# Two blocks of the conditioning product move from TensorE to VectorE, and a softmax scaling moves one step earlier

## What was changed

```diff
-        ADDED = {3: (48, 52), 8: (112, 116), 9: (128, 132), 10: (124,), 11: (120,)}
-        TAKEN = [0, 1, 3, 2, 4, 5, 8, 6, 9, 7, 10, 11]
-        BANK = {u: ADA_BANK[u in (1, 3, 5, 7, 8, 10)] for u in range(12)}
+        ADDED = {3: (48, 52), 6: (112, 116), 7: (128, 132), 8: (174, 178), 9: (174, 178), 10: (124,), 11: (120,)}
+        BESIDE_UNITS = (8, 9)
+        TAKEN = [0, 1, 3, 2, 4, 6, 5, 7, 8, 9, 10, 11]
+        BANK = {u: ADA_BANK[u in (1, 3, 6, 7, 8, 9, 10)] for u in range(12)}
...
+        BESIDE_STEPS = [n + 9 if n < 16 else n + 16 for n in range(32)]
...
-            (plan["lanes0"], range(KT * 4, KT * 8), (136, 140, 144, 148, 152, 156, 124, 120), range(3, 32, 2), 4,
-             range(KT * 8, KT * 10), (160, 164, 198), [6 + n * 22 // 32 for n in range(32)], {19: 8, 29: 9}),
+            (plan["lanes0"], range(KT * 4, KT * 6), (136, 140, 144, 148, 152, 156, 124, 120), range(3, 28, 3), 4,
+             range(KT * 6, KT * 8), (160, 164, 198), [6 + n * 22 // 32 for n in range(32)], {18: 6, 30: 7}),
+            (plan["beside0"], range(0), (), (27, 50), 0,
+             range(KT * 8, KT * 10), (182, 186), BESIDE_STEPS, {27: 8, 50: 9}),
...
+        freed_after = {a: 6 if a // KT in BESIDE_UNITS else 7 for a in every_block}
...
         def ada_total_pe(pe, u):
             pe.wait_ge(ada_added, ada_count[KT * u + KT - 1])
 
             pe.wait_ge(ada_evac, bank_free(u))
+            if u in BESIDE_UNITS:
+
+                pe.wait_ge(o_copied, 16 * (u - 7))
...
                     nc.vector.scalar_tensor_tensor(small[:, sm:sm + 2], small[:, sm + 4:sm + 6], -1.0, inv_q[:, 8 * qt + 2 * h:8 * qt + 2 * h + 2],
                                                    ALU.mult, ALU.mult).then_inc(sc_bias, 1)
+                    if gr["added"] is not None:
+                        ada_dve(dve, gr["added"] + s, (0,))
                     dve.wait_ge(sc_exp, 2 * n + 2)
...
                     nc.vector.scalar_tensor_tensor(a_sb[:, n % 2, 0:nk * P], e_sb[:, n % 2, 0, 0:nk * P], small[:, sm + 6:sm + 7], e1,
                                                    ALU.mult, ALU.add).then_inc(a_ready, 1)
+                    if gr["added"] is not None:
+                        ada_dve(dve, gr["added"] + s, (1,))
...
+                if l == 0 and step == POOL_AT[l] + 2:
+
+                    pool.wait_ge(ada_used, total_count[9][0])
+                    for k in range(XT):
+                        pool.dma_start(x_sb[:, k, :], t["x"][0, k * P:(k + 1) * P, :]).then_inc(x_loaded, 16)
...
         def wout_start_dve(dve, l):
+            if l == 0:
+
+                dve.wait_ge(x_loaded, 64)
...
                 nc.vector.tensor_scalar(small[:, sm:sm + 2], small[:, sm + 4:sm + 6], -X_SCALE, None, ALU.mult).then_inc(x_bias, 1)
-                yield
                 dve.wait_ge(x_exp, 2 * h + 2)
                 link(nc.vector.reciprocal(small[:, sm + 6:sm + 8], small[:, sm + 2:sm + 4]))
                 nc.vector.tensor_tensor(xe[:], xe[:], small[:, sm + 6:sm + 8].unsqueeze(2).to_broadcast([P, XT, SEQ]), ALU.mult).then_inc(x_p, 1)
+                yield
                 yield
```

More of the change, by code:

```diff
@@ L404, in build_program @@
                 g, j = piece_of(part, step)
-                g.ada_added.setdefault(j, []).append(a)
-            for lo, hi, step in zip([0] + ends, ends, group_steps):
+                if a // KT not in BESIDE_UNITS:
+                    g.ada_added.setdefault(j, []).append(a)
+            events = list(zip([0] + ends, ends, group_steps)) + [(len(todo), len(todo), s) for s in totals if s not in group_steps]
+            for lo, hi, step in sorted(events, key=lambda e: e[2]):
                 g, j = piece_of(part, step)
@@ L433, in build_program @@
         LANES0, LANES1 = plan["lanes0"][0].piece0, plan["lanes1"][0].piece0
-        opens = {1: 1, 2: 2, 3: 2, 4: 3, KT * 3: 13, KT * 3 + 1: 13, KT * 8: LANES0 + 4, KT * 8 + 1: LANES0 + 4, KT * 8 + 2: LANES0 + 4}
+        opens = {1: 1, 2: 2, 3: 2, 4: 3, KT * 3: 13, KT * 3 + 1: 13, KT * 6: LANES0 + 4, KT * 6 + 1: LANES0 + 4, KT * 6 + 2: LANES0 + 4}
         opens.update({KT * 4 + n: LANES0 + 7 for n in range(8)})
         opens.update({KT * 10 + n: LANES1 - 8 for n in range(4)})
+        opens.update({KT * 8 + n: plan["beside0"][0].piece0 + 4 for n in range(2)})
         ada_asked, pending = {}, every_block
+        freed_after = {a: 6 if a // KT in BESIDE_UNITS else 7 for a in every_block}
         for k in range(LANES1 + 3 * KT):
-            ada_asked[k] = [a for a in pending if max(ada_step[ada_prior[a]] + 7 if a in ada_prior else 0, opens.get(a, 0)) <= k]
+            ada_asked[k] = [a for a in pending if max(ada_step[ada_prior[a]] + freed_after[a] if a in ada_prior else 0, opens.get(a, 0)) <= k]
             pending = [a for a in pending if a not in ada_asked[k]]
@@ L443, in bank_free @@
         def bank_free(u):
-            users = [v for v in (0, 1, 2, 3, 4, 5, 6, 8, 7, 9, 10, 11) if BANK[v] == BANK[u]]
+            users = [v for v in (0, 1, 2, 3, 4, 6, 5, 7, 8, 9, 10, 11) if BANK[v] == BANK[u]]
             n = users.index(u)
@@ L541, in ada_pe, with ada_dve @@
             mm.then_inc(ada_used, 1)
-        def ada_dve(dve, a):
+        def ada_dve(dve, a, rows=(0, 1)):
             u, kt = divmod(a, KT)
-            if kt == 0:
-                wait_all(dve, {3: [(turn_T, 4 * XT), (nrm_ssq, XT)], 8: [(xt_T, 16)], 9: [(ring_used, LANES0 + RING)],
+            if kt == 0 and 0 in rows:
+                wait_all(dve, {3: [(turn_T, 4 * XT), (nrm_ssq, XT)], 6: [(xt_T, 16)], 7: [(ring_used, LANES0 + RING)],
+                               8: [(xt_T, 16)], 9: [(ada_used, total_count[8][0])],
                                10: evacuated(WOUT_CTX), 11: [(mod_T, 4)]}[u])
-            dve.wait_ge(ada_landed[ada_slot[a]], ada_landings[a])
-            if ada_count[a] > 1:
-                dve.wait_ge(ada_added, ada_count[a] - 1)
+            if 0 in rows:
+                dve.wait_ge(ada_landed[ada_slot[a]], ada_landings[a])
+                if ada_count[a] > 1:
+                    dve.wait_ge(ada_added, ada_count[a] - 1)
             for r, kb in enumerate(ADDED[u]):
+                if r not in rows:
+                    continue
                 if kt == 0:
@@ L557, in ada_dve @@
                                                          ALU.mult, ALU.add)
-            ins.then_inc(ada_added, 1)
+            if len(ADDED[u]) - 1 in rows:
+                ins.then_inc(ada_added, 1)
         def ada_total_pe(pe, u):
@@ L1244, in group_pe @@
                         pe.wait_ge(o_copied, n - 2)
+                    if s == 2 and n == 18:
+                        pe.wait_ge(ada_evac, 9)
                     for b in range(nk):
@@ L1374, in close_pe @@
                 if step == POOL_AT[l]:
+                    if l == 0:
+                        pe.wait_ge(ada_evac, 10)
                     pooling_pe(pe, 2 * l)
@@ L2631, in build_program @@
                 units_ = [(h, qt, 0 if qt < XT else 2, 4 if qt < XT else 2) for h in range(4) for qt in range(4 if l == 0 else 2)]
-                gr = dict(ada=(10, 12)[l], idle=0 if hg else 2, rest=0 if hg else (3, 4)[l], preps=preps, units=units_, m0=m, n0=n, c0=c0, closings=2 if l == 0 else 1, loads=[], evacs=[])
+                gr = dict(ada=(8, 12)[l], added=KT * (8 + hg) if l == 0 else None, idle=0 if hg else 2, rest=0 if hg else (3, 4)[l], preps=preps, units=units_, m0=m, n0=n, c0=c0, closings=2 if l == 0 else 1, loads=[], evacs=[])
                 for k, (tt, has_q) in enumerate(preps):
@@ L2665, in first_pool @@
             first = plan["lanes0"][2] if l == 0 else plan["lanes1"][1]
-            rows_ready = [(ada_used, max(total_count[u][0] for u in (7, 9, 11)[:2 + l]))] + stored_by(first)
+            rows_ready = [(ada_used, max(total_count[u][0] for u in ((5, 7), (9, 11))[l]))] + stored_by(first)
             following = (attn[l][1], stored_by(plan[f"beside{l}"][1 - l]))
```

10 lines of the change are left out of this document (6 added, 4 removed).

## The program it belongs to

```
def adaln_params(cond, w_ada, b_ada):
    mod = jax.nn.silu(cond) @ w_ada + b_ada          # w_ada[l]: 2048 x 6144
    shift, scale, gate = jnp.split(mod, 3, axis=-1)
...
h = rms_norm(x, norm_w) * (1 + scale) + shift        # per layer; hc from ctx in the same way
p = h @ w_in                                         # 2048 x 6144
a = softmax(q0 k0) - lam * softmax(q1 k1); o = a @ v # 8 heads, 64 + 64 wide
x_new = x + gate * (merged branches @ w_out)
...
p = softmax(q @ k.T * scale); o = p @ v              # cross-attention, 4 heads of 512, 256 memory rows
```

## The kernel as it stood

| what | value |
|---|---|
| median of 3 runs | 3476.8 us |
| the profiled execution | 3478.74 us, of it 3477.0 us span of the core |
| PE busy | 3446.3 us, 99% |
| VectorE (DVE) busy | 2044.6 us, 59% |
| ScalarE (ACT) busy | 1649.3 us, 47% |
| the core's 16 DMA engines | 56.4% + 8.4% of their span in the two large queues |
| granted TensorE clock | 0.999 of full speed |

### One profiled run, no edit

How to read it: one execution, slowest core, us unless ns; L and a number is a source line. 1 busy time by engine, 2 the same in 40 slices (tenths; PEclk the granted TensorE clock), 3 DMA queues, 4 the chain that set the end, 5 groups by cost and what they waited for, 6 DMA issues and landing times.

```text
span 3477.0 us, 44625 instructions
## 1 busy us (share of the span) xinstructions
PE 3446.3 (99%) x16522; PEld 2799.5 (81%) x16522; DVE 2044.6 (59%) x2477; ACT 1649.3 (47%) x2159; POOL 219.2 (6%) x407
## 2 busy tenths in 40 slices
PE   8999999999999999999999999999999999999999
PEld 5777777878888877888888888888888888888887
DVE  4666644643587656566457774656544566666544
ACT  5442234452355235545455554444454566666443
POOL 1010020101100011100010000000000000000000
PEclk9999999999999999999999999999999999999999
DMA  9989943424666845666777776765654666666665
GB/s 350 380 284 376 353 143 96 152 97 158 234 207 222 292 140 182 207 205 203 217 233 227 221 242 208 242 216 187 210 170 148 183 191 183 185 185 183 203 193 167
DMA packets 331246, 736.77 MB, mean 212 GB/s; under 512 B 26359, under 2 KB 26961, under 8 KB 327872
## 3 DMA queue, kind: packets, MB, share of 16 engines
q1 hardware_dynamic: 300512, 629.22, 56.4%
q0 software_dynamic: 30416, 104.14, 8.4%
q10 hardware_dynamic: 144, 1.05, 0.1%
HBM read 689.10 MB, written 45.21 MB: 211 GB/s over the span
## 4 chain that ended last, share of the span: by engine, by line
PE 96%; DVE 2%; DMA 1%; ACT 1%; issue 0%; POOL 0%; SPq 0%; ACTq 0%; POOLq 0%; DVEq 0%
PE psum L702 29%; PE psum L704 29%; PE psum L703 29%; PE psum L539 1%; PE psum L1230 1%; PE psum L1246 1%; PE psum L1238 1%; PE psum L1290 1%; DVE w_lo L602 1%; PE psum L2412 1%; PE psum L1275 0%; DMA w_raw<-xa_w_k 0%; PE psum L771 0%; PE psum L2054 0%; PE psum L1911 0%; PE psum L2222 0%
## 5 line engine op out<-in xcount | busy, mean ns | idle before, releaser
L602 DVE TENSOR_TENSOR w_lo<-w_raw,w_hi 128x1024 fp32r<-128x1024 f32 x997 | 1218.0, 1224 | 1191.9 <-ACT w_hi L594 1189.1
L594 ACT ACTIVATE w_hi<-w_raw 128x1024 fp32r<-128x1024 f32 x997 | 1052.4, 1059 | 1320.6 <-PE psum L704 1244.7
L702 PE MATMUL psum<-w_hi,a_hi 128*128 128x512 f32 x3072 | 1216.3, 396 | 0.8 <-DVE w_lo L602 0.8
L704 PE MATMUL psum<-w_hi,a_lo 128*128 128x512 f32 x3072 | 1197.4, 390 | 0.0
L703 PE MATMUL psum<-w_lo,a_hi 128*128 128x512 f32 x3072 | 1195.7, 389 | 0.0
L702 PEld LDWEIGHTS psum<-w_hi,a_hi 128*128 128x128 f32 x3072 | 577.0, 188 | 126.3 <-issue 9.3
L704 PEld LDWEIGHTS psum<-w_hi,a_lo 128*128 128x128 f32 x3072 | 576.5, 188 | 122.3
L703 PEld LDWEIGHTS psum<-w_lo,a_hi 128*128 128x128 f32 x3072 | 577.3, 188 | 115.3
L702 PE MATMUL psum<-w_hi,f_hi 128*128 128x512 f32 x704 | 276.0, 392 | 0.0
L704 PE MATMUL psum<-w_hi,f_lo 128*128 128x512 f32 x704 | 274.2, 390 | 0.0
L703 PE MATMUL psum<-w_lo,f_hi 128*128 128x512 f32 x704 | 273.9, 389 | 0.0
(11 more groups left out here) (389 smaller groups left out, 2830.5 us busy)
## 6 DMA issues: line engine op xcount, KB each, us to landing
w_raw<-w_in SPq DMA_DIRECT2D x416, 512.0 KB, 4.2
ada_raw<-w_ada SPq DMA_DIRECT2D x192, 512.0 KB, 6.9
w_raw<-ffn_w_up SPq DMA_DIRECT2D x176, 512.0 KB, 3.6
w_raw<-w_out SPq DMA_DIRECT2D x96, 512.0 KB, 4.5
w_raw<-ffn_w_down SPq DMA_DIRECT2D x88, 512.0 KB, 4.3
p<-stage POOLq DMA_DIRECT2D x152, 256.0 KB, 4.6
w_raw<-xa_w_k SPq DMA_DIRECT2D x32, 512.0 KB, 8.6
w_raw<-xa_w_v SPq DMA_DIRECT2D x32, 512.0 KB, 6.8
```

Of the source, the lines that this page charges most:

```text
L594: nc.scalar.activation(w_hi[:, slot], raw_of(k), ACT.Copy).then_inc(hi_ready, 1)
L602: nc.vector.tensor_tensor(w_lo[:, slot], raw_of(k), w_hi[:, slot].bitcast(F32), ALU.subtract).then_inc(lo_ready, 1)
L702: nc.tensor.matmul(acc, g.hi[:, tt, kt, :], w_hi[:, slot, kk, :], start=first, stop=False)
L704: mm = nc.tensor.matmul(acc, g.lo[:, tt, kt, :], w_hi[:, slot, kk, :], start=False, stop=last)
```

## Measured

Change in run time: -0.43%.

The changed kernel takes 3460.54 us (median of 5 runs, 3460.41 to 3463.08) against 3477.2 us for the kernel before in the same comparison (5 runs, 3475.93 to 3477.59). The ratio is 0.9957, with a 95% interval of 0.9945 to 0.9968: faster by 0.32 to 0.55%. The forecast was 3462.8 us, -14.0; measured is -16.7, inside the stated range.

A forecast was written before the change was run, and what follows sets the result against it. TensorE was taken to bound the kernel; lanes0 -14.2, lone totals in beside0 +2.4 and cross-attention -2.2 sum to -14.0 us, from 3476.8 to 3462.8 us, range 3458.5 to 3469.5.

The forecast's parts named there:

- the cross-attention: Four heads: TensorE's 0.55 us wait ahead of each head's transposes goes, -2.2 us in all.
- VectorE's lag: Layer 0's attention: next maxima late by 0.4 to 0.8 us, less than the 1.9 us a wide unit has in hand.
- What bounds: Whole kernel: TensorE, busy 3446.3 of 3477.0 us; work moved to VectorE costs nothing unless TensorE comes to wait.
- Lanes0: Stretch lanes0: multiplied blocks, groups and totals on TensorE fall from 34.0 to 19.8 us, -14.2 us.
- The wait at bank 4: Fifth group of lanes0: TensorE stops between units 4 and 5 for ScalarE's copy, 1.1 us with restart, bounds 0.4 and 2.0.
- Beside0, TensorE: Stretch beside0: two totals standing alone, 1.2 us each, add 2.4 us.
- Beside0, VectorE: Layer 0's attention: 64 row additions of 1.28 us, 82 us, are covered and cost nothing.
- VectorE's wait for the exponentials: Sign in the profile after: this wait comes near zero in layer 0.
- The rival at +8 us: Layer 0's attention: lag reaches 2.4 us, each of 16 wide units costs 0.5 us, 3471 us; chance 9%.
- Queues: Beside0's block and weight loads and the load of `x` arrive in time; nothing for both.
- The rule on the shared port: Beside0: row additions and GpSimd issues do not hold each other up; if they did, under 1.9 us, sum unchanged.
- My bound of 3: Cross-attention: the gain of 2.2 us was bounded by 0 and 3 us.

The follow-up runs named there:

- own_bank: The changed kernel with unit 5 in bank 7 and the totals of units 6 and 7 in bank 4; 3460.84 us.
- three_rows: The changed kernel with a third row addition of the same shape for each attention unit of layer 0; 3463.38 us.
- xa_alone: The kernel before with only the cross-attention's edit; 3473.72 us.
- asked_8: The changed kernel with each block of units 8 and 9 asked for 8 steps after the one that had its buffer, in place of 6; 3462.37 us.
- asked_9: The changed kernel with each block of units 8 and 9 asked for 9 steps after the one that had its buffer, in place of 6; 3537.69 us.
- four_rows: The changed kernel with two further row additions of the same shape for each attention unit of layer 0; 3497.87 us.

## Review

### Why the prediction was right, point by point

The sum held, -14.0 expected against -14.9 in the stages that the change touches. One of its terms, the cross-attention, was mis-sized by a quarter; the account of VectorE's lag was too dark, which cost nothing because the term was put at nothing; and 1.6 us of the profiled difference lie in stretches that the change does not aim at.

- **What bounds.** TensorE was the bound before, and is after. Its busy time fell by 15.5 us, VectorE's rose by 72.3, and the time followed TensorE.
- **Lanes0.** -14.2 expected, -14.4 measured, and the same to 0.1 us in all kernels with this edit and these banks and groups. The prices of the earlier trace rows (0.43 a block, 0.12 and 0.20 a group) gave groups of three and seven blocks to 0.01 us; two blocks took 1.04 and 1.05 us where they give 0.98. The wait at bank 4 was placed inside the fifth group and put at 1.1 us with the restart; TensorE stood there for 0.93, and own_bank shows 1.0 without it.
- **Beside0, TensorE.** +2.4 expected, +2.4 measured.
- **Beside0, VectorE.** 82 us at nothing, and nothing it was (79.8 by the records, as the first row of a unit is a multiply of 0.75 us). The lag was expected at 0.4 us, and 0.7 after the second wide unit; it is 0.40 and 0.20 behind the first pair of each head group and zero in the other 30 units. What the prediction had wrong there is TensorE's step: it took the first, short steps (29.5 us for four units) for all, and later ones take 29.9. Nor did VectorE's wait for the exponentials come near zero: it fell from 48.2 to 9.6 us in layer 0, and nearly all that is left is 0.49 us in each wide unit, as a gap of 1.70 less a row of 1.28 leaves. The prediction did not say where the cover ends; three_rows puts it at one further addition for each unit. The rival at +8 us did not occur, but its premise, 1.9 us in hand in a wide unit, was right: at a lag of 2.0 us in three_rows the first weight loads begin to wait.
- **Queues.** Landings near the lower end (4.0 us), the DMA engines 50% busy where 53 was expected, and no wait of VectorE for a block in the attention; the only one in the whole kernel, 0.3 us, lies elsewhere (0.5 before). A late block cost time only where I forced it, at +75 us. `x` was asked for at 807.9, 60 us before its use.
- **The rule on the shared port.** The 180 row additions stay within 1275 to 1287 ns and GpSimd's issues beside them at 0.54 to 0.58 us, as expected. By the rule of the Trainium skill (SBUF — State Buffer, "SBUF: two separate sides") an addition could have blocked an issue if it counted as a GpSimd operation that reads SBUF; here none was held for the time of an addition.
- **Cross-attention: the term that was mis-sized.** -2.2 expected, -2.9 measured in the changed kernel, and -3.0 by itself. I counted only the time that TensorE stood, 0.55 us a head. TensorE's matmuls otherwise overlap: each starts 0.23 us after the one before and lasts 0.39. A wait takes that overlap away as well. TensorE's timeline at the first head, before and then changed:

```profile
2551.30 0.39 PE L704 MATMUL psum<-w_hi,a_lo 128*128 128x512 f32 x1
2552.24 0.66 PE L2216 MATMUL psum<-ident,xe 128*128 128x128 f32 x4 [0.55 <-DVE xe L2284]
2552.66 0.47 PE L702 MATMUL psum<-w_hi,a_hi 128*128 128x512 f32 x1
```

```profile
2537.70 0.39 PE L720 MATMUL psum<-w_hi,a_lo 128*128 128x512 f32 x1
2537.93 0.60 PE L2253 MATMUL psum<-ident,xe 128*128 128x128 f32 x4
2538.29 0.48 PE L718 MATMUL psum<-w_hi,a_hi 128*128 128x512 f32 x1
```

  From the last product to the transposes it is 0.94 us before and 0.23 after: 0.71 less, 0.55 of standing and 0.16 of overlap. From the transposes to the next product it is 0.42 and 0.36, another 0.06, of which half comes back in the products behind. That is some 0.73 us a head, 2.9 in four. The 0.22 us that I gave to slower transposes, ahead of xa_alone, came from the chain, which holds them for 0.66 us before and for 0.44 after; but the chain counts from the end of the matmul before, so most of that is the overlap, and the four transposes themselves last 0.66 and 0.60. My bound of 3 held it, my value did not.
- **The rest of the difference**, 1.0 us in the opening and 0.6 in the middle, lies in stretches where both kernels do the same work but for the second load of `x`. The opening varies by more than that from execution to execution; of the middle's 0.6 us, 0.4 is the wait for a recurrence weight that before has and the changed kernel has not, and whether the rest is the change's stays open. Why the opening varies by 2.8 us was not looked into further; in each trace the chain there goes through landings of weights.

### What to carry to other kernels

Where one engine is the bound, price what leaves it per group: records, start, and the first instruction behind. A wait costs more than the idle time that the profile gives it, here 0.73 us for 0.55: measure it from start to start. Before moving work into another engine's gaps, add up that engine's whole round against the bound's, both in the steady part and not at its start, as here the additions that fit were free and the one that did not was paid in full, 1.26 us a unit. A just-in-time load can turn from free to dear within one step, as from asked_8 to asked_9: look at what stands ahead of it in its queue, and ask for it a step earlier than it seems to need.

### What was not expected of the hardware

- A wait of 0.55 us on TensorE in front of four 128x128 transposes cost 0.73 us of time. 0.16 us of the rest is the overlap of one matmul with the next (0.39 us long, 0.23 from start to start), and the first transpose behind a wait takes 0.33 us in place of 0.27.
- The first row of a unit, VectorE's multiply by a scalar alone (L566, one tensor in), takes 0.747 us for 128x1024 float32, the addition with two tensors (L568) 1.280.
- Operations of VectorE in a row start up to 0.1 us before the end that the trace gives for the one before (two row additions of 1.28 us together take 2.47), enough to turn a sum of 30.4 us for four units into a measured 29.6 to 29.9. Where each needs the result of the one before, as the further additions of four_rows, they don't overlap: from 541.39 to 543.90 two take 2.51 us.
